# Two short rows given once and copied to 128 partitions on the chip, in a two-layer gated convolution, pooling and expert-lookup kernel

### Which function is being tuned?

```python
c_act = silu(c)
for l in range(2):
    sh1, sc1, g1, sh2, sc2, g2 = split(c_act @ ada_w[l] + ada_b[l], 6)
    h = rmsnorm(x, norm1_g[l]) * (1 + sc1) + sh1
    za, zb, zp, zg = split(h @ w_in[l] + b_in[l])
    A = conv_branch(za, zb)              # za * sigmoid(zb), causal depthwise conv of 31 taps, LayerNorm, silu, product
    for group, w in enumerate((2, 4, 8, 16)):          # causal pooling, 256 channels a group
        cnt = minimum(t + 1, w)
        pooled[group] = (sum of zp over the last w tokens) / cnt - zp
    B = (pooled per group @ pool_w[l]) * pool_scale[l]
    x += g1 * ((sigmoid(zg[0]) * A + sigmoid(zg[1]) * B) @ w_out[l] + b_out[l])
    h = rmsnorm(x, norm2_g[l]) * (1 + sc2) + sh2
    x += g2 * peer(h)    # 8 heads, two top-16 of 128 keys each, 16 experts of 16384 a head: gelu(u . h) * weight * v
return rmsnorm(x, final_g)
```

### Which lines change?

The two rows are given once, as a tensor `in_lines` of 1 x 350 numbers (94 + 256), and `in_inputs` loses its last 350 columns (1902 to 1552). ScalarE issues the transfer of the row, into partition 0 of the tile `product`, and then that of the inputs. PE multiplies it with the first row of `mean_w`: a product over one partition, giving row / 1024 in all 128 partitions of PSUM bank 5. ScalarE copies it, times 1024, to the place in `inputs` where mask and inv were before, and signals GpSimd. The users of mask and inv are unchanged.

```diff
-NINPUT = NVEC + (KD + 1) * WIN + 64 * len(WINDOWS)
+NGIVEN = NVEC + KD * WIN
+NLINES = WIN + 64 * len(WINDOWS)
+NINPUT = NGIVEN + NLINES
...
+        lines = product[0:1, 0, 0:NLINES]
...
+        PICK_BANK, GATE_AT, LINES_BANK = MEAN_BANK, 64, 5
...
         @block.gpsimd
...
+            pool.wait_ge(lines_ready, 1)
             pool.wait_ge(inputs_in, 16)
...
         @block.scalar
-            act.dma_start(inputs[:, :], inputs_dram[:, :]).then_inc(inputs_in, 16)
+            act.dma_start(lines, lines_dram[:, :]).then_inc(lines_in, 16)
+            act.dma_start(inputs[:, 0:NGIVEN], inputs_dram[:, :]).then_inc(inputs_in, 16)
+            act.wait_ge(lines_mm, 1)
+            act.activation(inputs[:, NGIVEN:], ps[:, LINES_BANK, 0:NLINES], ACT.Copy,
+                           scale=float(D)).then_inc(lines_ready, 1)
             act.wait_ge(inputs_in, 16)
...
         @block.tensor
             pe.wait_ge(consts_ready, 1)
+
+            pe.wait_ge(lines_in, 16)
+            pe.matmul(ps[:, LINES_BANK, 0:NLINES], mean_w[0:1, :], lines, start=True, stop=True).then_inc(lines_mm, 1)
...
-                np.broadcast_to((t >= 0).astype(np.float32), (P, WIN)),
-                np.broadcast_to((1.0 / counts).astype(np.float32).reshape(1, -1), (P, 64 * len(WINDOWS)))], axis=1)),
+            "in_lines": np.concatenate([(t >= 0).astype(np.float32),
+                                        (1.0 / counts).astype(np.float32).reshape(-1)]).reshape(1, -1),
```

More of the change, by code:

```diff
@@ L91, with build @@
 NVEC = V_FG + KD
-NINPUT = NVEC + (KD + 1) * WIN + 64 * len(WINDOWS)
-def build(nc, inputs_dram, rows_dram, weights, experts, out):
+NGIVEN = NVEC + KD * WIN
+NLINES = WIN + 64 * len(WINDOWS)
+NINPUT = NGIVEN + NLINES
+def build(nc, inputs_dram, lines_dram, rows_dram, weights, experts, out):
     ctx = ExitStack()
@@ L182, in build @@
         SCORE_BANK, ROWS_BANK, V_BANK, CAST_BANK = 0, 2, 0, 2
-        PICK_BANK, GATE_AT = MEAN_BANK, 64
+        PICK_BANK, GATE_AT, LINES_BANK = MEAN_BANK, 64, 5
         inputs_in = sem("inputs_in")
+        lines_in = sem("lines_in")
+        lines_mm = sem("lines_mm")
+        lines_ready = sem("lines_ready")
         ring_full = [sem(f"ring_full{s}") for s in range(RING)]
@@ L1124, in given @@
         return nc.dram_tensor(name, shape, F32, kind="ExternalInput").ap()
-    args = [given("in_inputs", [P, NINPUT]), given("in_rows", [4, 512]),
+    args = [given("in_inputs", [P, NGIVEN]), given("in_lines", [1, NLINES]), given("in_rows", [4, 512]),
             given("in_weights", [len(STREAM), P, CHUNK]),
@@ L1185 @@
             "in_inputs": np.ascontiguousarray(np.concatenate([
-                vectors, window.T.reshape(KD, P, WIN).transpose(1, 0, 2).reshape(P, KD * WIN),
-                np.broadcast_to((t >= 0).astype(np.float32), (P, WIN)),
-                np.broadcast_to((1.0 / counts).astype(np.float32).reshape(1, -1), (P, 64 * len(WINDOWS)))], axis=1)),
+                vectors, window.T.reshape(KD, P, WIN).transpose(1, 0, 2).reshape(P, KD * WIN)], axis=1)),
+            "in_lines": np.concatenate([(t >= 0).astype(np.float32),
+                                        (1.0 / counts).astype(np.float32).reshape(-1)]).reshape(1, -1),
             "in_rows": rows, "in_weights": weights, **{f"in_experts{l}": experts[l] for l in range(DEPTH)}})
```

### What does the profiler show before the change?

One profiled execution on the slowest core, in us unless ns is written; L12 is line 12 of the kernel. 1 busy time (PEld: TensorE's weight loads), 2 busy tenths in 40 slices (PEclk: granted clock), 3 DMA queues, 4 the chain that ended last, 5 costly groups with the idle time before them and its releaser, 6 DMA issues.

```text
span 697.1 us, 6989 instructions; the slowest of 8 cores (692.3 to 697.1 us)
## 1 busy us (share of the span) xinstructions
PE 456.9 (66%) x2514; PEld 164.6 (24%) x2514; DVE 269.4 (39%) x585; ACT 132.2 (19%) x437; POOL 114.7 (16%) x147
## 2 busy tenths in 40 slices
PE   1579986775942646766666655667796463875675
PEld 0224422221431211211211211112233221331221
DVE  1024990213377222322232423332384356434343
ACT  3001132302011111111111211222126112222222
POOL 1000051000021211222212312310013003223220
PEclk9769997688865666676766997999998766587555
DMA  8999999999999999999999999999999999999993
GB/s 270 345 341 339 346 323 346 337 338 346 334 335 338 336 336 340 345 334 333 337 331 342 344 343 333 334 341 330 301 342 340 336 334 344 339 334 331 329 339 139
DMA packets 31865, 230.15 MB, mean 330 GB/s; under 512 B 3540, under 2 KB 3668, under 8 KB 4056
## 3 DMA queue, kind: packets, MB, share of 16 engines
q1 hardware_dynamic: 18008, 130.17, 54.9%
q0 software_dynamic: 13680, 98.57, 42.2%
q10 hardware_dynamic: 144, 0.97, 0.5%
HBM read 229.57 MB, written 0.13 MB: 330 GB/s over the span
## 4 chain that ended last, share of the span: by engine, by line
DMA 64%; PE 22%; DVE 6%; ACT 3%; issue 3%; SPq 1%; DVEq 1%; POOL 0%; ACTq 0%
DMA gather<-in_experts,idx 45%; DMA ring<-in_weights 19%; PE ps L940 13%; PE ps L1108 4%; DVE product L843 2%; PE ps L901 1%; PE ps L955 1%; SPq L347 1%; PE ps L1087 1%; PE ps L1028 1%; ACT wz L574 1%; ACT rows_sb L483 1%; ACT acts L567 0%; POOL gather L423 0%; DVE red L622 0%
## 5 line engine op out<-in xcount | busy, mean ns | idle before, releaser
L843 DVE SCALAR_TENSOR_TENSOR product<-gather,ps 128x1024 f32<-128x1024 f32 x94 | 114.8, 1221 | 239.0 <-DMA gather<-in_experts,idx 236.6
L1108 PE MATMUL ps<-gather,wz 128*32 128x256 f32 (+1 forms) x504 | 121.1, 695 | 122.3 <-ACT wz L574 122.3
L940 PE MATMUL ps<-ring,gather 128*32 128x256 f32 (+2 forms) x768 | 151.3, 569 | 26.9 <-DMA ring<-in_weights 15.0
L423 POOL DMA_INDIRECT gather<-in_experts,idx x93 | 87.8, 944 | 396.9 <-PE ps L1108 251.7
L1087 PE MATMUL ps<-h_rows,sel 128*128 128x512 f32 x188 | 91.6, 580 | 0.0
L940 PEld LDWEIGHTS ps<-ring,gather 128*32 128x32 f32 (+2 forms) x768 | 53.0, 145 | 115.3 <-issue 85.8
L901 PE MATMUL ps<-ring,c_act 128*32 128x256 f32 x768 | 66.1, 481 | 14.6 <-DMA ring<-in_weights 14.6
L567 ACT ACTIVATE acts<-dots 128x1 f32<-128x1 f32 x94 | 19.1, 203 | 295.4 <-DVE product L843 295.4
L1108 PEld LDWEIGHTS ps<-gather,wz 128*32 128x32 f32 (+1 forms) x504 | 20.7, 147 | 175.1 <-ACT wz L574 173.1
L1087 PEld LDWEIGHTS ps<-h_rows,sel 128*128 128x128 f32 x188 | 38.4, 253 | 80.3 <-issue 45.3
L483 ACT ACTIVATE rows_sb<-ps 128x512 f32<-128x512 f32 (+2 forms) x21 | 12.3, 586 | 157.8 <-PE ps L940 154.1
(11 more groups left out here) (138 smaller groups left out, 219.3 us busy)
## 6 DMA issues: line engine op xcount, KB each, us to landing
ring<-in_weights SPq DMA_DIRECT2D x124, 1024.0 KB, 32.7
gather<-in_experts,idx POOLq DMA_INDIRECT x93, 21.8
inputs<-in_inputs ACTq DMA_DIRECT2D x1, 951.0 KB, 9.9
out_x<-gather SPq DMA_DIRECT2D x1, 128.0 KB, 1.8
gather<-in_experts,idx_single POOLq DMA_INDIRECT x2, 16.5
product<-in_rows SPq DMA_DIRECT2D x1, 8.0 KB
```

Of the source, the lines that this page charges most:

```text
L423: pool.indirect_dma_start(gather[:, n % GBUF, :], None, experts[l][:, :], bass.IndirectOffsetOnAxis(ap=idx[:, half, pair:pair + 1], axis=0 ...
L843: dve.scalar_tensor_tensor(product[:, 0, :].rearrange("p (b n) -> p b n", b=2), gather[:, n % GBUF, 0:D].rearrange("p (b n) -> p b n", b=2 ...
L940: last = pe.matmul(ps[part * count:(part + 1) * count, bank, 0:width], src[:, k, at_:at_ + count], ring[:, slot, w:w + width], start=(k == 0),
L1108: last = pe.matmul(ps[q * s:(q + 1) * s, V_BANK, 0:width], wz[:, n % NWZ, 63 - col:63 - col + s], gather[:, n % GBUF, D + q * width:D + (q ...
```

### How long did it take before?

| what | us |
|---|---|
| median of three runs | 697.31 |
| lowest, highest of the three | 696.86, 699.61 |
| the profiled execution | 698.88 |
| its span, first to last instruction, slowest core | 697.1 |
| PE busy | 456.9 (66%) |
| VectorE busy | 269.4 (39%) |
| ScalarE busy | 132.2 (19%) |
| GpSimd busy | 114.7 (16%) |
| bytes moved on that core | 230.15 MB, mean 330 GB/s |

### Faster or slower?

Run time stayed within half a per cent, down by 0.16%.

The changed kernel takes 696.5 us (median of 15 runs, 695.48 to 698.93) against 697.95 us for the kernel before (median of 15, 696.86 to 699.61). The ratio is 0.9984 with a 95% interval of 0.9976 to 0.9991: 0.6 to 1.7 us faster, about 1.1. That is inside the forecast of no change that counts (0.5%), but a gain clear of noise, and the forecast gain of 0.5 us lies just outside its interval. The forecast time of 696.8 us is only 0.3 above the median, and that is partly luck: it started from 697.31, which 15 runs of before put 0.64 too low, and it took off too little.

The account below looks back on a forecast made before the run. The prediction took DMA engines that never rest as the bound. Bytes -0.6, small packets +0.1 and front chain 0 gave -0.5 us, from 697.31 to 696.8 us, range 695.2 to 699.0.

Parts of the forecast that it names:

- What bounds the kernel: Whole kernel: a fixed load of 230.15 MB through DMA engines that never rest, at 338 GB/s in the long stretch.
- Fewer bytes, -0.6 us: Inputs' transfer: 350 fewer numbers in each of 128 partitions, 179,200 bytes, save 0.6 us.
- two prices: Saved input bytes: 0.53 us by the long stretch's rate, 0.64 us by the inputs queue's share of the engines.
- The small transfer, +0.1 us: Added transfer of the 1400 B row: costs 0.1 us, between 0 and 0.8 us for some 32 packets.
- Row, product, copy, load at no cost: Front of PE and ScalarE: the added wait, product, copy and table load cost 0 on the path.
- `c_act` at 9.6 us: ScalarE's front: if the row lands early, inputs land and c_act starts at 9.6 us instead of 10.68.
- a late row: Front: c_act later than 10.7 us would show that the row landed late; the late case put it at 15.2.
- a second cover, the deep queue: Weight transfers at the front: 14 ring slots hold 43.4 us of transfer, so c_act 4.5 us later costs nothing.
- The eighth chunk at 33.3 instead of 33.86 us: Weight transfers: a sign of being right, the eighth chunk landing at 33.3 us instead of 33.86.
- the slow front: Rival, DMA from 6 to 12 us: the inputs slow it; curing all gives another 1.3 us, 695.5 us; chance 7%.
- The rate of the long stretch: Rival, 20 to 686 us: moved tensors change the transfer rate, 6.7 us for 1%; 701.6 at full spread; chance 5%.
- The saved time did reach the end: Rival, last gathers: engines, not the queue, set the end, so the time stays 697.3 us; chance 10%.

Follow-up runs that it names:

- ten doses: The changed kernel plus a third transfer of 3500 numbers in 128 partitions (1.79 MB) behind the inputs; ratio 1.0061 to the kernel before.
- b_full: The changed kernel without its saving: all 1902 input columns transferred, row, product, copy and table load kept; ratio 1.0005 to the kernel before.
- b_again: The changed kernel with all 1902 input columns transferred, row, product, copy and table load kept, measured a second time; ratio 1.0000 to the kernel before.
- e_late: The changed kernel with the inputs issued only when the second weight chunk has landed; ratio 0.9987 to the kernel before.

### Why was the prediction right or wrong?

- *What bounds the kernel*: right, and now shown: ten doses of bytes move the end by their price, while 12 us of delay at the front cost about 0.6 us at most, and perhaps nothing.
- *Fewer bytes, -0.6 us*: the right mechanism, too small. The mean spans give 0.8 to 0.9 for the whole change, 1.2 to 1.4 between the kernels with and without the saving. Of the two prices I had, the higher one (0.64 by the queue's share) was nearer, and still half of it. Both prices took the cost as going with the bytes at one rate; that held for bytes in a transfer of their own (0.585 us a dose), and not for these at the end of the inputs' rows. Why, stays open.
- *The small transfer, +0.1 us*: b_full and b_again put the whole of what was added at 0.27 ± 0.13. Inside the bound of 0.8, but that bound counted 16 closing packets for each transfer, and the row had one: two packets in all, 0.05 us at 384 ns each. What the rest is, the later issue of the inputs perhaps, no run separates.
- *Row, product, copy, load at no cost*: right, with durations within 0.1 us. The 2.0 us per transfer of the Trainium skill (DMA: Bandwidth & Descriptors, Anatomy of one DMA) did not show up in the time: the whole addition is the 0.27 above. The section gives them for transfers issued by GpSimd, and this row was issued by ScalarE. Its landing took at most 3.12 us from its issue (0.75 to 3.87).
- *`c_act` at 9.6 us*: wrong. I took 1.8 us off the landing for the fewer bytes and added 0.45 for the later issue, as though landing time went with bytes. With the row issued first the inputs' first packet came some 4 us after their issue in place of 1.8, and `c_act` at 13.24 us. The sign by which I wanted to know a late row, `c_act` after 10.7, was tied to the wrong cause too; the row was there at 3.87. The step rested on a second cover, the deep queue, which e_late confirmed, to within 0.6 us, for a delay of 12 us in place of 2.6.
- *The eighth chunk at 33.3 instead of 33.86 us*: 32.15, on average over the cores 1.3 us earlier. The right sign, and the same miss in size as the bytes.
- *The rivals*: the slow front was not cured: from 6 to 12 us the cores move 279 GB/s on average before and 274 after. That the gain came near the price of that cure (1.3 us) is chance. The rate of the long stretch stayed 338, to the three digits of the row, which leave room for 1 us either way. The saved time did reach the end.

### What carries over to other kernels?

When every slice of the page shows the DMA engines full, price an edit by its bytes over the rate of a long stretch, and let engine time at the front go at nothing as long as the queue is deep; replacing host-side copies of a row to 128 partitions by a product on an idle engine then gains its bytes' price, here 0.1 to 0.2% of the time. Expect a small price of this kind to be right in sign and off by a factor of two. And don't read a transfer's landing time as its size: look at when its first packet moves, and how many of the other queue have moved by then.

### What did the runs show of the hardware?

At the start, half a microsecond in the order of issue decided when the inputs began to move. Issued at 0.75 us, just before the first weight chunk, the inputs had 40 of 83 packets moved by 4 us; issued at 1.30, behind a 1.4 KB row and with weight chunks ahead, none. Over the cores the first packet of the inputs came 1.4 to 2.1 us after an issue at 0.75 (before), 3.9 to 4.7 after an issue at 1.30 (the changed kernel), and 4.0 to 4.5 after an issue at 10.3 to 11.5 (e_late). The Trainium skill (DMA: Bandwidth & Descriptors, Queues, rings and completion order) says that an engine takes turns between the queues that have work. Once the inputs' packets move, that fits: from 6 to 12 us 117 packets of their queue to 125 of the weights' on core 4. Whether the engines had the inputs' work in hand in the 4 us before, the trace doesn't show. With the weights ahead the transfer of 0.8 MB takes 11.7 to 13.2 us to land when issued at 1.3 us and 10.7 to 11.6 when issued at about 11.
